# Order of the products at the joints between sub-layers: all high parts of h first, low products last

## The edit

At each joint TensorE first multiplies h's high parts with the weights' high and low parts, for both groups, and multiplies h's low parts with the weights' high parts after that; the fourth block follows as before. VectorE makes three low parts between the two groups' updates of x and the other thirteen behind all updates. ScalarE makes the eight high parts of the first group ahead of their squares. GpSimd makes the low parts of three weight blocks before it adds squares. No product, transfer or buffer is added or dropped.

```diff
 # GpSimd
             def cross(p):
                 b0 = first_block(p)
-                low(b0)
-                if p == 0:
-                    low(b0 + 1)
-                after = {1: 1, 2: 2, 5: 3} if p else {1: 2, 5: 3}
+                for q in range(3):
+                    low(b0 + q)
                 for k in range(1, DC):
                     add_squares(p, 0, k)
-                    if k in after:
-                        low(b0 + after[k])
+                    if k == 4:
+                        low(b0 + 3)
...
 # ScalarE
-                after = {2: 1, 3: 2, 6: 3} if p else {1: 2, 6: 3}
+                rounds = {2: 1, 5: 2} if p else {1: 2}
                 for k in range(DC):
                     x_high(p, 0, k)
...
                     if p and k == 4:
                         last_squares(e, 1)
                         last_copy(e)
-                    if p and k == 5:
+                    if k in rounds:
+                        round_weights(b0 + rounds[k])
+                for k in range(5):
+                    x_square(p, 0, k)
+                    if p and k == 1:
                         post_root(e, 1)
-                    if k in after:
-                        round_weights(b0 + after[k])
+                round_weights(b0 + 3)
                 for k in range(DC):
                     x_high(p, 1, k)
-                    if k == 5:
-                        pre_root(p, 0)
+                    if k < 3:
+                        x_square(p, 0, 5 + k)
+                    x_square(p, 1, k)
+                pre_root(p, 0)
                 pre_root(p, 1)
...
 # VectorE
                 x_chunks(0, (0,))
                 x_chunks(0, (1,))
-                h_low(0, 0)
                 if p:
                     for i in range(1, n):
                         late(i, 1)
-                x_chunks(0, (2, 3))
-                h_low(0, 1)
-                h_low(0, 2)
...
+                for k in (2, 4, 6):
+                    x_chunks(0, (k, k + 1))
+                for k in range(3):
+                    h_low(0, k)
                 if p:
                     post_rstd(1)
...
+                for k in (0, 2, 4, 6):
                     x_chunks(1, (k, k + 1))
-                    h_low(1, k - 1)
+                for k in range(3, DC):
+                    h_low(0, k)
+                for k in range(DC):
                     h_low(1, k)
...
 # TensorE
+                block_ready(b0)
+                for k in range(5):
+                    h_high(0, k)
+                    part(0, 0, k, 0, 0)
+                    part(0, 0, k, 1, 0)
+                high_ready(1)
+                for k in range(5):
+                    part(0, 1, k, 0, 0)
+                for k in range(5, DC):
+                    h_high(0, k)
+                    part(0, 0, k, 0, 0)
+                    part(0, 0, k, 1, 0)
+                    part(0, 1, k, 0, 0)
+                if p:
+                    post_sums(e, 1)
+                block_ready(b0 + 1)
+                for k in range(DC):
+                    part(0, 1, k, 1, 0)
+                high_ready(2)
+                for k in range(DC):
+                    part(0, 2, k, 0, 0)
+                if p:
+                    post_spread(e, 1)
+                block_ready(b0 + 2)
+                for k in range(DC):
+                    part(0, 2, k, 1, 0)
+                for k in range(DC):
+                    h_high(1, k)
                     for q in range(3):
-                        chunk(0, q, k)
-                    if p and k == 5:
-                        post_spread(e, 1)
+                        part(1, q, k, 0, 0)
+                        part(1, q, k, 1, 0)
                 for k in range(DC):
+                    h_low(0, k)
                     for q in range(3):
-                        end = chunk(1, q, k)
+                        part(0, q, k, 0, 1)
+                pre_sums(p, 0)
+                for k in range(DC):
+                    h_low(1, k)
+                    for q in range(3):
+                        end = part(1, q, k, 0, 1)
                         if k == DC - 1:
                             used(end, b0 + q)
-                    if k == 4:
-                        pre_sums(p, 0)
                 block_ready(b0 + 3)
...
```

More of the change, by code:

```diff
@@ L635, in x_high, with x_square @@
                 A(H[:, c, 0, GROUPS[g]], XT[:, c, GROUPS[g]], ACT.Copy, scale=vec(l, "norm_g", 2 * s * DC + c)).then_inc(sem(f"h_hi{g}"), 1)
+            def x_square(p, g, k):
+                c = DC - 1 - k
                 A(SQ[:, k - 1, GROUPS[g]] if k else ACC[:, GROUPS[g]], XT[:, c, GROUPS[g]], ACT.Square).then_inc(sem(f"squares{g}"), 1)
@@ L1062, in cross @@
                         late(i, 1)
-                x_chunks(0, (2, 3))
-                h_low(0, 1)
-                h_low(0, 2)
[L1066 to L1070, removed]
+                for k in (2, 4, 6):
+                    x_chunks(0, (k, k + 1))
+                for k in range(3):
+                    h_low(0, k)
                 if p:
                     post_rstd(1)
[L1073 to L1077, removed]
+                for k in (0, 2, 4, 6):
                     x_chunks(1, (k, k + 1))
-                    h_low(1, k - 1)
+                for k in range(3, DC):
+                    h_low(0, k)
+                for k in range(DC):
                     h_low(1, k)
-                h_low(1, DC - 1)
                 pre_rstd(0)
@@ L1547, in cross, with part @@
                 e, b0 = p - 1, first_block(p)
-                def chunk(g, q, k):
+                def part(g, q, k, w, j):
                     c = DC - 1 - k
-                    pe.wait_ge(sem(f"h_ready{g}"), p * DC + k + 1)
[L1552 to L1556, removed]
-                        chunk(0, q, k)
-                    if p and q == 1:
-                        post_sums(e, 1)
@@ L1560, in cross, with high_ready, h_high, h_low @@
-                for k in range(4, DC):
+                    return MM(psetg(q, g), (WHI, WLO)[w][(b0 + q) % NSLOT][:, c, :], H[:, c, j, GROUPS[g]],
+                              start=k == 0 and w == 0 and j == 0, stop=k == DC - 1 and j == 1)
+                def high_ready(q):
+                    pe.wait_ge(sem(f"hi_ready{(b0 + q) % NSLOT}"), (b0 + q) // NSLOT + 1)
+                def h_high(g, k):
+                    pe.wait_ge(sem(f"h_hi{g}"), p * DC + k + 1)
+                def h_low(g, k):
+                    pe.wait_ge(sem(f"h_ready{g}"), p * DC + k + 1)
@@ L1574, in cross @@
                     end = products(3, (b0 + 3) % NSLOT, c, H[:, c], c == 0, c == DC - 1)
-                    if c == 0:
+                    if c == 1:
                         pre_sums(p, 1)
-                    if c == 1:
+                    if c == 2:
                         pre_spread(p, 0)
-                    if c == 2:
+                    if c == 4:
                         pre_spread(p, 1)
```

## What the kernel has to compute

```python
x = x + 0.5 * rmsnorm(swiglu(rmsnorm(x, g[0]), w_gate, w_up, w_down), g[1])
h = rmsnorm(x, g[2])
u = h @ w_in                       # then four mixers on the columns of u
x = x + rmsnorm(concat(mixers) @ w_out, g[3])
x = x + 0.5 * rmsnorm(swiglu(rmsnorm(x, g[4]), w_gate2, w_up2, w_down2), g[5])
```

## The kernel as it stood

| | |
|---|---|
| median of 3 runs | 2780.58 us (2775.3 to 2784.17) |
| profiled execution | 2783.7 us, span 2781.9 us, mean granted clock 0.965 |
| PE busy | 2669.9 us (96%) |
| DVE busy | 990.8 us (36%) |
| ACT busy | 754.2 us (27%) |
| POOL busy | 902.4 us (32%) |
| chain that ended last | PE 88%, DVE 6%, DVEq 2% |

### One profiled run, no edit

One profiled execution on the slowest core, in us unless ns is written; L12 is line 12 of the kernel. 1 busy time (PEld: TensorE's weight loads), 2 busy tenths in 40 slices (PEclk: granted clock), 3 DMA queues, 4 the chain that ended last, 5 costly groups with the idle time before them and its releaser, 6 DMA issues.

```text
span 2781.9 us, 48442 instructions
## 1 busy us (share of the span) xinstructions
PE 2669.9 (96%) x20994; PEld 2610.7 (94%) x20994; DVE 990.8 (36%) x1483; ACT 754.2 (27%) x1074; POOL 902.4 (32%) x444
## 2 busy tenths in 40 slices
PE   8999999998889999999999999999988899999998
PEld 7999999898779999999999999999977799999998
DVE  5222201775554522210252221038655544222102
ACT  4222211422422422221242222123133133222211
POOL 4333333433111533333253333334221034333331
PEclk9999999999699999999999999999997989999999
DMA  3222222323002222222222222222230022222221
GB/s 110 75 75 69 72 77 63 84 59 116 12 3 63 60 75 75 75 71 75 75 61 75 72 71 77 72 80 60 69 96 10 2 70 76 72 72 75 72 75 67
DMA packets 356052, 188.38 MB, mean 68 GB/s; under 512 B 16330, under 2 KB 354086, under 8 KB 355912
## 3 DMA queue, kind: packets, MB, share of 16 engines
q1 hardware_dynamic: 355668, 186.25, 23.0%
q10 hardware_dynamic: 244, 0.08, 0.0%
HBM read 179.50 MB, written 6.80 MB: 67 GB/s over the span
## 4 chain that ended last, share of the span: by engine, by line
PE 88%; DVE 6%; DVEq 2%; issue 1%; DMA 1%; ACT 1%; ACTq 0%; SPq 0%
PE ps L1506 27%; PE ps L1508 26%; PE ps L1507 26%; PE ps L1500 1%; DVE xT L1003 1%; DVE h_split L1023 1%; PE ps L1979 1%; PE ps L1963 1%; PE ps L1975 1%; PE ps L1525 1%; DVE ps L999 1%; PE ps L1668 1%; PE ps L1830 0%; DVEq L1016 0%; PE ps L1908 0%
## 5 line engine op out<-in xcount | busy, mean ns | idle before, releaser
L553 POOL TENSOR_TENSOR w_lo<-w_raw,w_hi 128x1024 fp32r<-128x1024 f32 (+1 forms) x330 | 781.0, 2368 | 1635.5 <-ACT w_hi L620 1634.4
L1506 PE MATMUL ps<-h_split,w_hi 128*128 128x384 f32 (+1 forms) x3808 | 1206.9, 317 | 40.0 <-DVE h_split L1023 29.6
L1508 PE MATMUL ps<-h_split,w_lo 128*128 128x384 f32 (+1 forms) x3808 | 1190.0, 313 | 0.0
L1507 PE MATMUL ps<-h_split,w_hi 128*128 128x384 f32 (+1 forms) x3808 | 1180.1, 310 | 0.0
L1506 PEld LDWEIGHTS ps<-h_split,w_hi 128*128 128x128 f32 x3808 | 721.6, 189 | 55.9 <-DVE h_split L1023 33.2
L1508 PEld LDWEIGHTS ps<-h_split,w_lo 128*128 128x128 f32 x3808 | 728.0, 191 | 0.0
L1507 PEld LDWEIGHTS ps<-h_split,w_hi 128*128 128x128 f32 x3808 | 723.9, 190 | 0.5
L620 ACT ACTIVATE w_hi<-w_raw 128x1024 fp32r<-128x1024 f32 (+1 forms) x330 | 342.1, 1037 | 823.9 <-DMA w_raw<-in_ffn_w_down 365.6
L1506 PE MATMUL ps<-hidden_split,w_hi 128*128 128x384 f32 (+1 forms) x1344 | 419.6, 312 | 0.0
L1508 PE MATMUL ps<-hidden_split,w_lo 128*128 128x384 f32 (+1 forms) x1344 | 416.5, 310 | 0.0
L1093 DVE TENSOR_TENSOR scratch<-ps,square_sums 128x640 f32<-128x640 f32 x176 | 144.4, 824 | 755.8 <-PE ps L1508 754.0
(11 more groups left out here) (311 smaller groups left out, 1750.4 us busy)
## 6 DMA issues: line engine op xcount, KB each, us to landing
w_raw<-in_ffn_w_gate SPq DMA_DIRECT2D x88, 512.0 KB, 3.8
w_raw<-in_ffn_w_up SPq DMA_DIRECT2D x88, 512.0 KB, 3.8
w_raw<-in_ffn_w_down SPq DMA_DIRECT2D x64, 448.0 KB, 3.3
w_raw<-in_w_in SPq DMA_DIRECT2D x42, 512.0 KB, 4.0
w_raw<-in_ffn_w_down SPq DMA_DIRECT2D x32, 512.0 KB, 3.5
w_raw<-in_w_out SPq DMA_DIRECT2D x16, 512.0 KB, 3.6
token_rows<-in_x_prompt SPq DMA_DIRECT2D x4, 512.0 KB, 6.2
k_cache<-in_cache_sb_k SPq DMA_DIRECT2D x2, 1024.0 KB, 5.6
```

Source lines behind the costliest of these rows:

```text
L553: nc.gpsimd.tensor_tensor(WLO[s][:, 0:n], RAW[s][:, 0:n], WHI[s][:, 0:n].bitcast(F32), ALU.subtract).then_inc(sem(f"lo_ready{s}"), 1)
L1506: MM(out, hi, mov[:, 0, cols], start=first, stop=False)
L1507: MM(out, hi, mov[:, 1, cols], start=False, stop=False)
L1508: return MM(out, lo, mov[:, 0, cols], start=False, stop=last)
```

## Timing with the edit

Faster: a run takes 1.0% less time than it did.

The changed kernel takes 2751.45 us (median, 2749.94 to 2752.24) against 2780.46 us before (one execution more than in the table above): a ratio of 0.9899, 95% interval 0.9886 to 0.9911, so about 29 us less. Its profiled execution took 2749.94 us.

A forecast was written before the change was run, and what follows sets the result against it. TensorE, busy for 96% of the span, was taken to bound the kernel. Waits 22 plus clock 8 minus crowded low parts 3 gave 27 us, from 2780.6 to about 2753 us, range 2733 to 2772.

The forecast's parts named there:

- Some 22 of the 33 us of waits go: At the joints: of TensorE's 33.2 us of waits for low parts of h, some 22 us would go.
- The reading behind the term: Profile before: TensorE waits for h's low parts about 5 us at each of five joints behind an output norm.
- the 2 us left per joint: At each joint, 2 us of TensorE's waits would stay, as high products alone can't fill the time of VectorE's updates.
- Of the clock's 15 us about 8 come back: Behind the joints' long waits, half clock loses about 3 us on average, 15 in all; about 8 would return.
- Crowded low parts at the end cost about 3 us: Low parts of h, moved behind all updates of x, would crowd there and cost about 3 us.
- The feared opposite: At joint ends, low products wait for sixteen low parts at half clock: 8 us more per joint, about 2795 us; slower 0.04.

## Review

### Why the prediction was right, and where its terms were not

The time was foreseen as 2753 us (2733 to 2772) and came out as 2751.45 us. The direction and the mechanism held, but each of the three terms of the sum (waits, clock, crowded low parts) was off. That the sum came within 2 us is luck: in the profiled executions the terms were 15.8, 18.0 and 0 us where 22, 8 and -3 were forecast, 33.8 instead of 27, and the medians lie 4.8 us closer together than these two executions.

**The main cause.** TensorE no longer waits for h's low parts at the joints between sub-layers, because its first products need high parts only and VectorE delivers the updates of x for them in one run. About half of the gain is waiting time, and the other half is the full clock that TensorE keeps when the long waits are gone. TensorE's and VectorE's new orders are both needed. With the whole change except VectorE's order the kernel took 2781.05 us, no gain at all (ratio 1.0005). With TensorE's new order alone it took 2804.86 us, 25.6 us more than before. With VectorE's updates moved ahead and TensorE still on the old order it took 2792.35 us. The number behind it is the run of the first group's eight updates of x at joint 1: 16.6 us before, 9.6 us after.

**"Some 22 of the 33 us of waits go."** Too much. TensorE's waits for low parts (33.2 us) did vanish, and with them a wait of 5.0 us at joint 0, at the start of the program, that the profile puts down to "issue" and the forecast left out. But 18.6 us of waits for high parts took their place, and waits for the diagonal of a norm grew from 1.7 to 6.0 us. Over the span TensorE's idle time fell by 15.8 us (112.0 to 96.2). The reading behind the term was off as well: the waits for low parts were 5.7 to 6.8 us at each of the joints 1 to 5, and not about 5. The step that failed is the 2 us left per joint. At joints 1, 3 and 4 it was near (2.6, 2.4 and 2.4 us of waits for high parts), but at joints 2 and 5, behind the mixers, 5.3 and 5.0 us remain. There VectorE's run of eight updates took 11.1 us instead of 9.6, as a copy and a sum of the last output's second group stand between the second update and the third.

**"Of the clock's 15 us about 8 come back."** Too little. TensorE's busy time fell by 18.0 us with the same 20994 products. By the trace's record of the granted clock, TensorE worked 45.8 us at half clock at the six joints before and 12.9 us after, which is worth some 16 us, half of the difference, as work at half clock takes twice as long. The larger part of the miss is at the five joints behind an output norm: 37.0 us at half clock before (18.5 us lost, not 15), of which only 9.5 us are left, so that some 14 us came back. Joints 1, 3 and 4 now keep full clock, and it still falls at joints 2 and 5, where the long waits for high parts stand. Those two before, then after, each over about 50 us from just ahead of the first update of x (length, busy us and count of PE, PEld, DVE, ACT, POOL, then the granted clock):

```profile
898.00:947.00 49.00, 43.65 (x277) 42.15 (x276) 36.10 (x64) 23.18 (x47) 23.78 (x19) 0.90 0.24 67
...
2269.00:2321.00 52.00, 47.01 (x286) 45.25 (x286) 37.02 (x66) 23.96 (x49) 24.35 (x19) 0.87 0.25 69
```

```profile
883.00:930.00 47.00, 43.65 (x280) 41.63 (x279) 35.97 (x63) 22.81 (x46) 22.71 (x19) 0.93 0.26 72
...
2241.00:2289.00 48.00, 44.19 (x290) 41.69 (x289) 38.33 (x65) 23.25 (x48) 23.86 (x19) 0.96 0.28 77
```

The other part is joint 0, which the estimate left out. TensorE had waited 4.69 us in one piece there for the first low part and then worked at half clock, 8.7 us before and 3.4 after, which is worth 2.7 us; the stretch from 14 to 50 us shows it, before and after:

```profile
14.00:50.00 36.00, 30.99 (x184) 28.80 (x183) 22.78 (x27) 16.93 (x37) 20.32 (x18) 0.81 0.14 36
```

```profile
14.00:50.00 36.00, 35.03 (x230) 33.92 (x229) 27.08 (x31) 19.69 (x41) 22.14 (x18) 0.96 0.27 69
```

That the clock is a cause with a price of its own, and not only a sign of the waits, was shown by itself: the kernel before, with 156 unused products put into its waits at the joints and nothing else touched, took 2764.36 us, 15 us less, and its granted clock over the first 16 us of joint 1 was 1.00 instead of 0.86. So about half of the gain is clock. The Trainium skill, "TensorE: Matmul & The Clock Gate", Part 1, names a half-rate state of 1.2 GHz and a full one of 2.4 GHz, set by how busy the engine has been. By that rule, shorter waits pay twice, once as time and once as clock; the trace agrees, with granted clocks of 0.50 and 1.00, and the filled kernel bears out the second payment.

**"Crowded low parts at the end cost about 3 us."** They cost nothing that the profile shows. They did get slower, from a median of 609 to one of 989 ns, as GpSimd's work stands in their way more often: it was under way when 57 of the 96 began, against 41 before. But nobody is listed as waiting for them: TensorE has the high products of both groups ahead of them. The feared opposite, half clock among the low products and 2795 us, did not come. TensorE's clock over the 46 us of joint 1 is 1.00, and at joints 2 and 5 it was full again before the second group's first update, and so before any low product. The hold-up itself is real. In the Trainium skill, "SBUF — State Buffer", section "Who interferes with whom", a VectorE instruction with two SBUF inputs contends with a GpSimd instruction that reads SBUF, and one with at most one SBUF input, outside the two-port modes, does not. The trace before agrees. The low part reads x and h from SBUF: the 55 that began while GpSimd was idle took at most 0.61 us, and the 41 that began while it was at work 0.66 to 2.73 us. The update of x, which has one input in PSUM, never took more than 0.62 us in 88 times, 49 of them begun beside GpSimd's work. So a low part between two updates can hold up the chain for 2.4 us instead of its own 0.61, and moving the low parts behind the updates shortens it.

**What the prediction did not name.** GpSimd's new order, three weight blocks' low parts ahead of the squares, is a necessary part where ScalarE makes the squares late: with GpSimd's old order put back the kernel took 2768.62 us, some 16 us of the gain lost, and TensorE waited 15.2 us in six pieces for a weight block's low part. ScalarE's squares behind all high parts could not be shown to matter: with them put back in between it took 2755.25 us, at a ratio (0.9903, 0.9879 to 0.9926) that covers that of the full change.

### What to carry to other kernels

When TensorE waits for the slower half of a split operand, order its products by which half exists first, but move the producers with it: the engine that feeds the first half must run without the second half in its way, and the engine that feeds the weights too, or the new order loses more than it saves. Price a long wait of TensorE by the half clock behind it as well as by its length, and look at busy and idle time apart, as one can hide what the other shows. Parts that wait on a contended port belong where nobody waits for them.

### What was not expected of the hardware

The kernel before became 15 us faster by doing more: 156 added products, about 28 us at the 0.18 us from start to start that the trace shows for 384 columns. TensorE's idle time fell by 21.4 us (112.0 to 2763.2 - 2672.6 = 90.6) and, without the added 28 us, its busy time by some 25 us.

Short waits were cheap in clock and not in time, though not free. With the whole change except VectorE's order, TensorE waited 53.1 us for high parts in 49 pieces of at most 2.1 us; its granted clock at joint 1 was 0.89 in the first stretch and 1.00 in the second, though the engine was busy for only 11.81 of 16 us there:

```profile
485.00:501.00 16.00, 12.60 (x77) 11.12 (x76) 14.19 (x22) 8.27 (x15) 6.98 (x3) 0.89 0.53 153
501.00:517.00 16.00, 11.81 (x74) 10.39 (x72) 13.87 (x26) 8.77 (x23) 13.08 (x13) 1.00 0.00 1
```

Its busy time over the span was 12.3 us less than that of the kernel before, though it waited longer. After the full change, on the other hand, the clock fell at joint 2, at 891.0 us, behind one wait of the weight load of 1.78 us and during another of 1.16 us.
